# Fourier mixing of folded tokens and features, with mirror tokens added in PSUM and mirror weight rows added and subtracted on GpSimd

## What was changed

- Input: the norm writes the tokens of stage `fo` in a mirrored order, token 511 - i behind token 256, so that token n and token 512 - n stand in two runs of columns.
- Feature transform: instead of 96 matmuls of 512 columns there are 96 of 256 columns. The matmuls of a run of tokens and of its mirror run add into the same PSUM tile, the second with the sign of the sines turned, so that tokens come out folded. A small product keeps token 0 (`fl`).
- Token transform: instead of 192 matmuls of 512 columns there are 48 of 258 columns, four in plain fp32 for token 0 and a small product for feature 128 of each group (`ft`, 4).
- Output: `fourier_w` is loaded as rows 0 to 127 of each group and their mirror rows, GpSimd adds and subtracts the two (eight operations of 128 x 1024), and the sums and differences are split as weight blocks without a load of their own. Instead of 192 matmuls of 512 columns there are 192 of 256 or 258 columns and eight in plain fp32 of 258 columns.
- The update of `X` by one tile of 512 tokens is four VectorE operations of about 256 columns instead of one of 512, since sums and differences are put together for both mirror halves.
- The loads and GpSimd's work for the first two of the four weight pairs are placed in the second pass of `f10`. Ten blocks are split in the stage instead of eighteen.

The core of the diff, with the lines taken out left out:

```diff
+    def fold(i, s):
+        return FOLD[2 * (i % 2) + s][:, :]
+    def results(g):
+        return bank["ft", g].rearrange("p (a b) -> p a b", a=2)[:, :, 0:258]
+    def spectrum(a, g):
+        return a[:, 2048 + g * 516:2564 + g * 516].rearrange("p (a b) -> p a b", a=2)
+    ROW0, LONE, NGATE = OSQ[0:4, 0:130], OSQ[0:4, 136:394], OSQ[:, 400:408]
...
+        def fold_in(i):
+            assert len(descs) % UPB == 0
+            for n in ("B", "A"):
+                descs.extend([(n, i, u % 4, 2 * i + u // 4) for u in range(UPB)])
...
+                    fold_in(1)
                 for m in range(8):
                     between = {}
                     if f0 + nf == FT:
...
+        def three(o, l, r, start, stop):
+            mm(o, l[0], r[0], start, False)
+            mm(o, l[0], r[1], False, False)
+            return mm(o, l[1], r[0], False, stop)
+        def cut(pair, rows, cols):
+            return [a[rows, cols] for a in pair]
...
         def fourier(xs):
             nonlocal released
...
+            *groups, gb, _ = unit([(("cg", 0, k * 128, c * 128, 128, 128, 0),) for k in range(2) for c in range(4)], 8)
+            *tokens_, tb, _ = unit([(("ct", 0, t * 128, c * 128, 128, 128, 0),) for t in range(2) for c in range(4)], 8)
+            every = slice(0, 128)
+            sides = [(slice(1, 129), slice(257, 385)), (slice(129, 257), slice(385, 512))]
+            q.wait_ge("wlo", gb)
+            for p in range(2):
+                outs = [take(("fc", p, t), 512) for t in range(2)]
                 for g in range(2):
...
+                    for k in range(2):
+                        hi, lo, step, _ = xs[(2 * p + g) * 2 + k]
+                        q.wait_ge(*step)
+                        for t, (bk, prior) in enumerate(outs):
+                            if g == k == 0:
+                                for u in prior:
+                                    q.wait_ge(*u)
+                            for n, side in enumerate(sides[t]):
+                                c = k * 512 + n * 256
+                                m = three(bk[0:side.stop - side.start, g * 256:(g + 1) * 256], cut((hi, lo), every, side), cut(groups, every, slice(c, c + 256)),
+                                          k == n == 0, k == n == 1)
+                            if g == k == 1:
+                                m.then_inc(*did("pe_done", ("tile", ("fc", p, t))))
+            bk, prior = take(("fl",), 512)
+            for u in prior:
+                q.wait_ge(*u)
+            for k in range(2):
+                m = three(bk[0:4, 0:130], cut((HH, HL), every, slice(k * 512, 4096, 1024)), cut(groups, every, slice(k * 512, k * 512 + 130)),
+                          k == 0, k == 1)
+            m.then_inc(*did("pe_done", ("tile", ("fl",)), ("wfree", gb)))
+            released += 1
+            upto["groups"] = allowed()
+            q.wait_ge("wlo", tb)
+            for g in range(4):
+                bk, prior = take(("ft", g), 1024)
+                for u in prior:
+                    q.wait_ge(*u)
+                for t in range(2):
+                    q.wait_ge("fsplit", g // 2, t)
+                    o = t * 1024 + g * 256
+                    three(bk[:, 512:770], cut((AH, AL), every, slice(o + 128, o + 256)), cut(tokens_, every, slice(t * 512 + 254, t * 512 + 512)),
+                          t == 0, t == 1)
+                    three(bk[:, 0:258], cut((AH, AL), every, slice(o, o + 128)), cut(tokens_, every, slice(t * 512, t * 512 + 258)), t == 0, False)
+                q.wait_ge("row0")
+                mm(bk[:, 0:258], ROW0[:, 0:128], ident[0:4, g:g + 1].broadcast_to([4, 258]), False, True).then_inc(*did("pe_done", ("tile", ("ft", g))))
+            bk, prior = take(("ft", 4), 512)
+            for u in prior:
+                q.wait_ge(*u)
+            for t in range(2):
+                three(bk[0:4, 0:258], cut((AH, AL), every, slice(t * 1024 + 128, t * 1024 + 1024, 256)), cut(tokens_, every, slice(t * 512, t * 512 + 258)),
+                      t == 0, False)
+            mm(bk[0:4, 0:258], ident[0:4, 0:4], ROW0[:, 128:129].broadcast_to([4, 258]), False, True).then_inc(
+                *did("pe_done", ("tile", ("ft", 4)), ("wfree", tb)))
+            released += 1
+            upto["tokens"] = allowed()
+        def fourier_out():
+            nonlocal released
+            every = slice(0, 128)
+            for m in range(8):
+                if m % 2 == 0:
+                    *sums, cb_, _ = unit([("C", m // 2)] * UPB, UPB)
+                    *diffs, sb_, _ = unit([("S", m // 2)] * UPB, UPB)
+                    if m < 4:
+                        fold_in(2 + m // 2)
+                bk, prior = take(("fw", m), 1024)
+                for u in prior:
+                    q.wait_ge(*u)
+                q.wait_ge("wlo", cb_)
+                q.wait_ge("wlo", sb_)
+                for g in range(4):
+                    if m == 7 and g == 2:
+                        squares("f11")
+                    q.wait_ge("fx", g)
+                    o = 2048 + g * 516
+                    w = slice((m % 2 * 4 + g) * 128, (m % 2 * 4 + g + 1) * 128)
+                    three(bk[:, 512:768], cut(diffs, every, w), cut((AH, AL), every, slice(o + 260, o + 516)), g == 0, g == 3)
+                    three(bk[:, 0:258], cut(sums, every, w), cut((AH, AL), every, slice(o, o + 258)), g == 0, False)
+                q.wait_ge("lone weights")
+                q.wait_ge("fx", 4)
+                i = mm(bk[:, 0:258], LW[m // 4][0:4, m % 4 * 128:m % 4 * 128 + 128], LONE, False, True)
+                if m % 2:
+                    released += 2
+                    i.then_inc(*did("pe_done", ("tile", ("fw", m)), ("wfree", cb_), ("wfree", sb_)))
+                else:
+                    i.then_inc(*did("pe_done", ("tile", ("fw", m))))
+                upto["fw", m] = allowed()
...
             def scaled(k):
                 use = ("n", st, k)
                 if GBEFORE[use]:
                     q.wait_ge("gdone", GBEFORE[use])
+                if st == "fo":
+                    q.wait_ge("x", up, k)
+                    for a, b in ((slice(0, 257), slice(0, 257)), (slice(257, 512), slice(511, 256, -1))):
+                        e.scalar_tensor_tensor(out=G(use)[:, a], in0=X(k)[:, b], scalar=mcol(l, 3 * i + 1, k, 0), in1=bk[:, b], op0=ALU.mult,
+                                               op1=ALU.mult).then_inc(*did("dve_done", *([("nx", st, k)] if a.start else []),
+                                                                           *([("free", ("sp", st))] if a.start and k == 7 else [])))
...
@@ -1975,26 +2057,37 @@
                     stream(upto["wo", m, 6])
         def fourier():
...
+            q.wait_ge("mod", 1, 5)
+            e.tensor_scalar(NGATE, MOD[:, 224:240:2], -1.0, None, ALU.mult).then_inc(*did("dve_done", ("minus gate",)))
+            for p in range(2):
+                if p:
+                    part(upto[LAST["fo"]], 2)
+                for t in range(2):
+                    o = t * 1024 + p * 512
+                    q.wait_ge("fhi", p, t)
+                    e.tensor_tensor(AL[:, o:o + 512], bank["fc", p, t], f32(AH[:, o:o + 512]), ALU.subtract).then_inc(
+                        *did("dve_done", ("fsplit", p, t), ("free", ("fc", p, t))))
+            stream(upto["groups"])
+            for g in range(4):
+                q.wait_ge("fxhi", g)
+                e.tensor_tensor(spectrum(AL, g), results(g), f32(spectrum(AH, g)), ALU.subtract).then_inc(
+                    *did("dve_done", ("fx", g), ("free", ("ft", g))))
+            stream(upto["tokens"])
             for m in range(8):
+                bk, up, down = bank["fw", m], X(m)[:, 1:256], X(m)[:, 511:256:-1]
+                gate, minus = mcol(1, 5, m, 0), NGATE[:, m:m + 1]
                 q.wait_ge("tile", ("fw", m))
...
                 q.wait_ge("x", "f10", m)
...
+                q.wait_ge("minus gate")
+                e.scalar_tensor_tensor(out=X(m)[:, 0:257], in0=bk[:, 0:257], scalar=gate, in1=X(m)[:, 0:257], op0=ALU.mult, op1=ALU.add).then_inc(
+                    *did("dve_done", ("fup", m)))
+                e.scalar_tensor_tensor(out=down, in0=bk[:, 1:256], scalar=gate, in1=down, op0=ALU.mult, op1=ALU.add).then_inc(
+                    *did("dve_done", ("fdown", m)))
+                q.wait_ge("fup", m)
+                e.scalar_tensor_tensor(out=up, in0=bk[:, 513:768], scalar=gate, in1=up, op0=ALU.mult, op1=ALU.add).then_inc(*did("dve_done"))
+                q.wait_ge("fdown", m)
+                e.scalar_tensor_tensor(out=down, in0=bk[:, 513:768], scalar=minus, in1=down, op0=ALU.mult, op1=ALU.add).then_inc(
+                    *did("dve_done", ("x", "fo", m), ("free", ("fw", m))))
...
                         q.wait_ge("whi", b)
                         e.tensor_tensor(lo, raw_block(s), f32(hi), ALU.subtract).then_inc(*did("pool_done", ("wlo", b)))
+                elif order[s][0] == "A":
```

(135 more changed lines are left out.)

15 lines of the change are left out of this document (3 added, 12 removed).

## What the kernel has to compute

```python
def fourier_mix(h, w_f):
    b, n, d = h.shape
    hg = h.astype(jnp.float32).reshape(b, n, N_FOURIER_GROUPS, FOURIER_GROUP)   # 4 groups of 256
    f = jnp.fft.fft2(hg, axes=(1, 3), norm="ortho").real
    return f.reshape(b, n, d).astype(h.dtype) @ w_f
...
    x = x + mx[5] * fourier_mix(hx, fourier_w[f])      # hx = modulate(rms_norm(x), ...)
```

## Baseline

| what | before |
| --- | --- |
| median of 3 runs | 3668.65 us (3666.8 to 3677.08) |
| profiled execution, its own time | 3665.2 us |
| span of the profiled execution | 3663.4 us |
| mean granted TensorE clock | 0.969 of full speed |
| TensorE matmuls busy | 3504.5 us, 96% of the span, 17,062 instructions |
| VectorE busy | 1906.5 us, 52% |
| ScalarE busy | 1260.7 us, 34% |
| GpSimd busy | 341.8 us, 9% |
| chain of waits that ended last, by engine | PE 86%, DVE 9%, ACT 3%, POOL 1% |
| read from HBM | 344.11 MB |

### Profiler output for the unedited kernel

One profiled execution on the slowest core, in us unless ns is written; L12 is line 12 of the kernel. 1 busy time (PEld: TensorE's weight loads), 2 busy tenths in 40 slices (PEclk: granted clock), 3 DMA queues, 4 the chain that ended last, 5 costly groups with the idle time before them and its releaser, 6 DMA issues.

```text
span 3663.4 us, 40433 instructions
## 1 busy us (share of the span) xinstructions
PE 3504.5 (96%) x17062; PEld 2878.6 (79%) x17062; DVE 1906.5 (52%) x2634; ACT 1260.7 (34%) x1783; POOL 341.8 (9%) x196
## 2 busy tenths in 40 slices
PE   7999998999889999999999999989999998999998
PEld 5888887788768887888787888766788876678886
DVE  6434344566646454644344333586664548656464
ACT  5313123344433222322233222334442432444242
POOL 1212001111100000000000000420100033010001
PEclk8999999999989999999999999989999999999999
DMA  5323341111116352635213232210232222013221
GB/s 225 121 87 127 102 145 47 35 35 35 32 61 207 126 196 98 204 126 168 94 58 103 92 98 98 81 57 6 75 104 98 92 81 77 6 52 104 98 98 58
DMA packets 95941, 348.83 MB, mean 95 GB/s; under 512 B 10768, under 2 KB 11280, under 8 KB 95248
## 3 DMA queue, kind: packets, MB, share of 16 engines
q1 hardware_dynamic: 94464, 343.07, 27.9%
q10 hardware_dynamic: 1296, 3.18, 0.2%
HBM read 344.11 MB, written 2.10 MB: 95 GB/s over the span
## 4 chain that ended last, share of the span: by engine, by line
PE 86%; DVE 9%; ACT 3%; issue 1%; POOL 1%; DMA 0%; SPq 0%; ACTq 0%; DVEq 0%; POOLq 0%
PE PS L356 85%; DVE CAC L2072 2%; ACT G L1238 1%; DVE ST L1878 1%; PE PS L432 1%; DVE WL L1611 1%; DVE X L2051 1%; DVE PTL L1861 1%; POOL SM L2366 0%; ACT WH L1037 0%; ACT PTH L1219 0%; DVE X L2048 0%; DVE HL L2056 0%; DVE G L1718 0%; DVE ST L2163 0%
## 5 line engine op out<-in xcount | busy, mean ns | idle before, releaser
L356 PE MATMUL PS<-HH,WH 128*128 128x512 f32 (+1 forms) x3120 | 1193.8, 383 | 32.0 <-DVE HL L1727 14.2
L356 PE MATMUL PS<-HL,WH 128*128 128x512 f32 (+1 forms) x3120 | 1176.5, 377 | 0.0
L356 PE MATMUL PS<-HH,WL 128*128 128x512 f32 (+1 forms) x3120 | 1172.9, 376 | 0.0
L1611 DVE TENSOR_TENSOR WL<-RAW,WH 128x1024 fp32r<-128x1024 f32 x462 | 582.4, 1266 | 756.2 <-ACT WH L1037 756.1
L1037 ACT ACTIVATE WH<-RAW 128x1024 fp32r<-128x1024 f32 x496 | 522.1, 1056 | 1137.9 <-PE PS L356 1124.8
L356 PEld LDWEIGHTS PS<-HH,WH 128*128 128x128 f32 x3120 | 594.5, 191 | 149.6 <-DVE HL L1727 16.5
L356 PEld LDWEIGHTS PS<-HL,WH 128*128 128x128 f32 x3120 | 594.4, 191 | 109.7 <-issue 5.8
L356 PEld LDWEIGHTS PS<-HH,WL 128*128 128x128 f32 x3120 | 592.8, 190 | 108.6
L356 PE MATMUL PS<-AH,WH 128*128 128x512 f32 x1392 | 526.7, 378 | 1.7 <-DVE WL L1611 1.7
L356 PE MATMUL PS<-AL,WH 128*128 128x512 f32 x1392 | 524.1, 377 | 0.0
L356 PE MATMUL PS<-AH,WL 128*128 128x512 f32 x1392 | 522.9, 376 | 0.0
(11 more groups left out here) (288 smaller groups left out, 3261.9 us busy)
## 6 DMA issues: line engine op xcount, KB each, us to landing
RAW<-wst SPq DMA_DIRECT2D x624, 512.0 KB, 3.3
FM<-wst SPq DMA_DIRECT2D x16, 512.0 KB, 14.3
X<-xT SPq DMA_DIRECT2D x1, 2048.0 KB, 11.1
out<-X SPq DMA_DIRECT2D x8, 256.0 KB, 2.0
Y<-yT SPq DMA_DIRECT2D x1, 1024.0 KB, 13.1
PTF<-cb SPq DMA_DIRECT2D x1, 1024.0 KB, 16.2
PTF<-cb ACTq DMA_DIRECT2D x1, 1024.0 KB, 4.9
HM<-sg ACTq DMA_DIRECT2D x4, 256.0 KB, 3.7
```

The source lines that it names most:

```text
L356: return e.matmul(o, l, r, start=start, stop=stop)
L1611: e.tensor_tensor(lo, raw_block(s), f32(hi), ALU.subtract).then_inc(*did("dve_done", ("wlo", b)))
```

## A guess before measuring

TensorE was taken to bound the mixer: 113 us of matmuls become 46, which takes off 67 us; 7 us come back, so 60 us are gained, giving 3609 us, between 3599 and 3626 us 8 times in 10.

## On the chip

The edit saved 1.5% of the run time.

The kernel with the change takes 3616.41 us (median of 4 runs, 3615.33 to 3617.57) against 3670.84 us before (4 runs): 54.4 us less. The ratio is 0.985 with a 95% interval of 0.9833 to 0.9867, which is 49 to 61 us. The profiled execution after has a span of 3615.6 us, so the two profiles differ by 47.8 us only; the executions of the kernel before lie between 3665 and 3677 us, and the profiled one, with 3665.2 us, was among the fastest. The traces are therefore compared by stage.

What follows compares the result with a forecast made beforehand.

Steps and rivals of the forecast that it cites:

- fall by 60 us: Whole mixer: 67 us taken off TensorE's products, 7 us given back elsewhere, 60 us gained.
- The distances: Time per TensorE matmul, read from the feed-forward stage: 0.235 us for 512 columns, 0.117 us for 256.
- 113 us: Mixer before the change: 480 matmuls of 512 columns at 0.235 us each on TensorE.
- The feature transform: Mixer's feature transform goes at VectorE's pace, 1.5 us a block against TensorE's 1.4: 1 to 2 us back.
- The 3 us for the clock: Start of the feature transform, behind a stretch with clock 0.73: 3 us more if pauses keep the clock low.
- The plain fp32 products: Thirteen plain fp32 matmuls in the mixer, taken for four short ones each, 0.45 us: 6 us.
- 1 to 2 us of waits: Output product: a tile costs TensorE 3.3 us and VectorE 2.9 us, close, so 1 to 2 us of waits.
- 1 us was predicted: End of the mixer: the last update of X ends 1 us later.
- GpSimd's folds: Folds of weight rows, about 3 us each on GpSimd, run ahead of their use and should hide.

## Looking back

### Why the prediction was right, and where its terms were off

The prediction was 3609 us, from 3599 to 3626, for the reason that TensorE bounds the mixer and has far fewer columns to do; 3616.41 us was measured. The mechanism held. The mixer was to fall by 60 us, from 121.9 to about 62, and took 71.1 in the trace, 9.2 us more.

**The main cause is that TensorE has fewer columns to do.** Before, 480 products of 512 columns took 114.9 us from the mixer's first product, at 1831.45 us, to the end of its last, at 1946.39. After, 336 products of about 256 columns, a little over a third of the columns, take 61.8 us together with twelve small products, thirteen in fp32 and the waits. With every product of the kernel before cut to 256 columns, and nothing else changed (half of the transform is left out), the mixer fell from 121.9 to 83.9 us: 38 of the 50.8 us came with all 18 weight blocks still in place. With each output product of the changed kernel issued twice, the mixer rose from 71.1 to 86.3 us, while the weight blocks, loads and folds stayed. So most of the gain does not need the fewer weight blocks. The other 12.8 us came with 144 products fewer in the token transform (at 0.117 us each 17 us of TensorE, an estimate) and with eight blocks fewer, less what the change adds; how much the fewer blocks give by themselves was not measured.

**The distances were right for 256 columns and a little large for 512.** 0.117 us for 256 columns, read from the feed-forward stage, held in the mixer (0.12 us). For 512 columns 0.235 us was taken, where the feed-forward stage's 0.70 us for three gives 0.233; in the mixer before 24 products at full clock took 5.44 us (1845.41 to 1850.85), 0.227 each. 480 of these are 109 us. That 113 us came near the measured 114.9 is in part luck: the rest was a start at half clock (the first 24 products took 8.52 us instead of 5.44), a wait of 1.68 us for a split weight block and the eight one-column products of the next norm's sum of squares.

**The feature transform was better than predicted.** It was to go at the pace of the norm on VectorE, with up to 3 us more for a low clock, 16 to 17 us in all; it took 13.7 us (1831.54 to 1845.20). The norm gave a block each 1.45 us, as predicted, but TensorE never waited for it: the clock was half until 1835.6, over the first 19 products at 0.21 us, some 1.8 us lost, and meanwhile the norm got ahead. So the two costs did not add up. The 3 us for the clock were charged to the changed kernel alone, though the kernel before started its mixer at half clock as well.

**The plain fp32 products were mis-sized.** They were taken for 0.45 us each, four short products. They added 0.81 to 0.84 us, 0.37 us more: 2 us more in the token transform, which took 10.3 us instead of about 8.4. The Trainium skill's page "FP8 and Floating Point Precision" says under "TensorE Precision Notes" that true fp32 is four passes through the array; as an estimate from that, four short products at 0.117 us are 0.47 us. The trace does not agree with that as a price: it has 0.81 to 0.84 us. Of the eight in the output most was hidden: without them the mixer was 2.6 us shorter, not 6.5.

**The step that failed is the output product and its end.** "1 to 2 us of waits" were predicted, from VectorE's 2.9 us a tile against TensorE's 3.3. The output took 37.8 us (1855.53 to 1893.29) instead of 28. TensorE had no gap up to the middle of the last tile, but went at 3.69 us a tile instead of 3.3, which is the fp32 product's higher cost. There it waited 4.39 us for GpSimd's sum of squares of `X`, which eight one-column products read for the norm behind. From the chain of waits after (start us, us, what), first one turn of the loop that brought `X`, then the end of it:

```profile
1864.69 0.02 ACT G L1151
1864.72 0.52 issue
1865.23 1.05 ACT WH L1112
...
1866.31 2.67 DVE WL L1685 x2
1868.98 0.40 DVE X L2082
...
1872.14 0.02 ACT G L1151
```

```profile
1881.19 2.59 DVE WL L1685 x2
1883.78 0.40 DVE X L2082
...
1885.44 0.64 ACT G L1151
...
1886.15 1.27 POOL ACC L2484
...
1887.47 5.82 PE PS L389 x22
```

TensorE after:

```profile
1880.73 0.70 PE L389 MATMUL PS<-OSQ,LW 4*128 4x258 f32 x2
...
1882.79 0.29 PE L389 MATMUL PS<-AH,WL 128*128 128x258 f32 x1
1887.47 1.87 PE L389 MATMUL PS<-CST,ACC 128*128 128x1 f32 x8 [4.39 <-POOL ACC L2484]
...
1892.05 1.23 PE L389 MATMUL PS<-OSQ,LW 4*128 4x258 f32 x2
...
1902.63 0.79 PE L389 MATMUL PS<-HH,WH 128*128 128x512 f32 x1 [2.38 <-DVE HL L1809]
```

The same place before, TensorE and then GpSimd:

```profile
1831.45 0.80 PE L356 MATMUL PS<-WH,HH 128*128 128x512 f32 x1 [2.38 <-DVE HL L1727]
...
1943.97 0.95 PE L356 MATMUL PS<-CST,ACC 128*128 128x1 f32 x8
...
1946.00 0.39 PE L356 MATMUL PS<-HH,WL 128*128 128x512 f32 x1
...
1953.36 0.80 PE L356 MATMUL PS<-HH,WH 128*128 128x512 f32 x1 [2.38 <-DVE HL L1727]
```

```profile
1941.64 1.31 POOL L2384 TENSOR_TENSOR ACC<-ACC,G 128x512 f32<-128x512 f32 x1 [4.13 <-ACT G L1076]
```

The sums of busy times, 2.9 against 3.3 us, left out the order of the work. Behind every second update of `X`, ScalarE squares the tile and only then rounds two weight blocks; VectorE waits for the first of them, subtracts for both, and only then updates the next two tiles of `X`. That turn takes 7.45 us for two tiles (1864.69 to 1872.14), about as long as TensorE's 7.39 us, so there is no slack in which VectorE could catch up: its updates of the third, fifth and seventh tile each began 2.3 us behind the end of the product. The seventh tile's product ended at 1881.43; VectorE split weight blocks until 1883.78, and four half updates, a square and GpSimd's 1.27 us put the sum at 1887.42. TensorE had only half of the last tile, 1.7 us, to do meanwhile.

In the kernel before, the sum was ready at 1942.95 and TensorE came to it at 1943.97, with no wait: the update was one operation with no split ahead of it, and 18 of the 24 products of the last tile, 4.1 us, stood ahead of the sum. The change put it behind 12 of 24 products that are half as long. Without the splits ahead of the update TensorE would still have waited about 2 us (an estimate, 4.39 less 2.35).

Behind the wait the granted clock stands at 0.56 and 0.50, and the rest of the tile, with the eight products of the sum, takes 5.82 us. From the last output product to the next stage 9.3 us pass instead of 7.0: 0.9 us of that are the four half updates of the last tile of `X` (1 us was predicted), and the other 1.5 us are the norm's products at that clock (1.87 and 2.08 us instead of 1.05 and 1.41). With the sum of squares put behind the last tile, and nothing else changed, the last tile finished at full clock, the mixer took 64.5 us and the kernel 3609.7 us: 6.6 of the 9.2 us by which the mixer took longer than predicted hung on the place of this wait.

That the result still fell inside the range is in part luck: the output product took 10 us too long, and the feature transform's 3 us too few and the kernel before's 2 us more than estimated stood against it.

**GpSimd's folds (the additions and subtractions of mirror weight rows) were hidden, as predicted.** Eight operations of 2.4 to 3.4 us ran before TensorE needed them; TensorE's table of waits shows no wait for a fold.

### What to carry to other kernels

When a change cuts the work of the engine that bounds a stage, recompute the stage not only by busy sums but by the loop that feeds and drains it: here the busy sums left VectorE 0.4 us of slack a tile, but ScalarE's and VectorE's order of splits and updates took 7.45 us a pair of tiles, and TensorE, with its output products half as long, 7.39 us. Look then at every place where the fast engine meets a value of the slow ones, above all in the middle of its last tile: count the work that is left ahead of the wait (1.7 us here, 4.1 before) against the chain that brings the value. Moving one wait behind the independent work was worth 6.6 us, since the pause also cost clock. A small product in plain fp32 with four rows cost as much here as seven of the fp32r products of the same width.

### What the runs showed of the hardware

VectorE and GpSimd held each other up. A split of 128 x 1024 took 1.22 us alone; one that began at 1846.76, while GpSimd folded until 1848.36, took 2.68 us and ended 1.1 us behind the fold. It works the other way too: in the feed-forward stage a split began during a fold and took 2.75 us, and the fold behind, which began while that split still ran, took 3.38 us instead of 2.40. VectorE and GpSimd after (start us, duration us, instruction):

```profile
1842.23 1.22 DVE L1685 TENSOR_TENSOR WL<-FOLD,WH 128x1024 fp32r<-128x1024 f32 x1
...
1846.76 2.68 DVE L1685 TENSOR_TENSOR WL<-FOLD,WH 128x1024 fp32r<-128x1024 f32 x1 [0.41 <-ACT WH L1112]
...
1859.31 0.49 DVE L2082 SCALAR_TENSOR_TENSOR X<-PS,MOD,X 128x257 f32<-128x257 f32 x1 [1.09 <-PE PS L389]
```

```profile
1737.19 2.40 POOL L2450 TENSOR_TENSOR FOLD<-RAW 128x1024 f32<-128x1024 f32 x1 [287.25 <-DMA RAW<-wst]
1739.55 3.38 POOL L2451 TENSOR_TENSOR FOLD<-RAW 128x1024 f32<-128x1024 f32 x1
...
1843.62 2.40 POOL L2450 TENSOR_TENSOR FOLD<-RAW 128x1024 f32<-128x1024 f32 x1 [24.44 <-DVE WL L1685]
1845.97 2.39 POOL L2451 TENSOR_TENSOR FOLD<-RAW 128x1024 f32<-128x1024 f32 x1
```

```profile
1737.93 2.75 DVE L1685 TENSOR_TENSOR WL<-RAW,WH 128x1024 fp32r<-128x1024 f32 x1 [2.22 <-ACT WH L1112]
```

Updates of X, which read one operand from PSUM, were not slowed by a fold: the one at 1859.31, during the fold of 1858.39 to 1860.76 us, took 0.49 us like the others. The Trainium skill's page "SBUF — State Buffer" says in "SBUF: two separate sides" that the two engines share a pair of ports by an exclusive lock, which a VectorE operation with two SBUF inputs takes for its whole length; the trace agrees with 2.68 and 3.38 us. None of these lay on the chain that ended last: from 1831.54 to 1862.98 us, and around the folds at 1737 us, that chain is TensorE alone.

TensorE's clock was at half behind an idle stretch of 4.39 us (the changed kernel, eight one-column products in 1.87 us) and behind one of 2.34 us (the sum of squares put behind the last tile, 1.86 us), and at full behind one of 0.77 us (the output products issued twice, 1.05 us for the same eight). Reading `X` backwards, from token 511 down, cost nothing that shows: 0.47 us in either direction for 255 columns.
